# Two sets of retention scratch tiles, and the SSM weights loaded in the SSM pass

### What does this kernel compute?

```python
h = rms_norm(x, norm1_g) * (1 + sc1) + sh1
z = h @ w_in                                   # q, k, v, g, u, gate_r, gate_s: 4608 columns
q, k = rotary(q, pos), rotary(k, pos) * 128 ** -0.5
scores = (q @ k.T) * decay                     # per head (4 heads of 128), chunks of 128 tokens
ret = scores @ v + (q * q_in) @ r              # r is the state before the chunk
r = chunk_decay * r + (k * k_out).T @ v
ret = rms_normalize(ret) * silu(g)
ssm = gelu(s5(u)); ssm = ssm * sigmoid(ssm @ w_glu)
merged = sigmoid(gate_r) * (ret @ w_br) + sigmoid(gate_s) * (ssm @ w_bs)
x = x + gt1 * (merged @ w_out)
h2 = rms_norm(x, norm2_g) * (1 + sc2) + sh2
x = x + gt2 * (relu(h2 @ w_up) ** 2 @ w_down)
```

### Which lines change?

In passR, fifteen scratch tiles and the two tiles `rt` get a second copy, and a tile T uses the set T % 2; every key of theirs carries that index, and the columns of `stat` are separate too. The loads of `winS` and `wglu` (3.5 MB as bf16, in 20 transfers, issued by GpSimd) move from passR to the start of passS, ahead of `wbs` and `wout`. The PSUM banks and the order in which the program lists the operations are the same.

```diff
-        def frontend(xs, xkey, A_, sh_, Akeys, shkeys, hb, hT, junk32, jk=('junk32',), hbk='hb', hTk='hT', part=0):
+        def frontend(xs, xkey, A_, sh_, Akeys, shkeys, hb, hT, junk32, jk=('junk32',), hbk='hb', hTk='hT', part=0, scol=0):
...
+            c0_ = scol
+            k0_, k1_, k2_ = ('stat0', scol), ('stat1', scol), ('rstd', scol)
...
-            winS_pf = AR.alloc_tail([8, 1536], BF16)
-            wglu_pf = AR.alloc_tail([4, 512], BF16)
-            cast_load_rows(winS_pf[:, :, 0:512], w_in, 8, 'winS0', 2048, 2560)
-            cast_load_rows(winS_pf[:, :, 512:1536], w_in, 8, 'winS1', 3584, 4608)
-            cast_load_rows(wglu_pf, w_glu, 4, 'wglu')
...
+            rtB = [AR.alloc([4, 128], F32) for _ in range(2)]
+            dbl = {}
+            for nm_, shp_, dt_ in (('junk32', [D], F32), ('hb', [D], BF16), ('hT', [8, 128], BF16), ('qr', [4, 128], BF16),
+                                   ('kr', [4, 128], BF16), ('kd', [4, 128], BF16), ('vb', [512], BF16), ('sg', [512], F32),
+                                   ('gs', [4, 128], F32), ('qkT', [8, 128], BF16), ('qsT', [4, 128], BF16), ('Pm', [4, 128], BF16),
+                                   ('retf', [4, 128], BF16), ('retT', [4, 128], BF16), ('hbj', [512], BF16)):
+                dbl[nm_] = AR.alloc(shp_, dt_)
+            slot = [dict(junk32=junk32, hb=hb, hT=hT, qr=qr, kr=kr, kd=kd, vb=vb, sg=sg, gs=gs, qkT=qkT, qsT=qsT, Pm=Pm,
+                         retf=retf, retT=retT, hbj=hbj, rt=rt), dict(dbl, rt=rtB)]
...
-                frontend(xs2[sl], ('xs', sl), modR[1], modR[0], [('modA', 1)], [('modA', 0)], hb, hT, junk32)
+                frontend(xs2[sl], ('xs', sl), modR[1], modR[0], [('modA', 1)], [('modA', 0)], hb, hT, junk32,
+                         jk=(('junk32', sl),), hbk=('hb', sl), hTk=('hT', sl), scol=4 * sl)
...
-                op('act', ACP(vb, bank(bv)), [pk(bv)], ['vb'])
-                op('act', ACT(sg, bank(bg), AF.Sigmoid), [pk(bg)], ['sg'])
-                op('dve', TT(gs.rearrange("p h d -> p (h d)"), bank(bg), sg, MUL), [pk(bg), 'sg'], ['gs'])
+                op('act', ACP(vb, bank(bv)), [pk(bv)], [('vb', sl)])
+                op('act', ACT(sg, bank(bg), AF.Sigmoid), [pk(bg)], [('sg', sl)])
+                op('dve', TT(gs.rearrange("p h d -> p (h d)"), bank(bg), sg, MUL), [pk(bg), ('sg', sl)], [('gs', sl)])
...
+            cast_load_rows(winS[:, :, 0:512], w_in, 8, 'winS0', 2048, 2560)
+            cast_load_rows(winS[:, :, 512:1536], w_in, 8, 'winS1', 3584, 4608)
+            cast_load_rows(wglu, w_glu, 4, 'wglu')
             cast_load_rows(wbs, w_bs, 4, 'wbs')
             cast_load_rows(wout, w_out, 8, 'wout')
```

More of the change, by code:

```diff
@@ L493, in load_mod @@
                 dma_load(t_, modd[ty, ix], ('modA', ix))
-        def frontend(xs, xkey, A_, sh_, Akeys, shkeys, hb, hT, junk32, jk=('junk32',), hbk='hb', hTk='hT', part=0):
+        def frontend(xs, xkey, A_, sh_, Akeys, shkeys, hb, hT, junk32, jk=('junk32',), hbk='hb', hTk='hT', part=0, scol=0):
             jk = list(jk)
-            op('act', ACT(hb, xs, AF.Square, accum_out=stat[:, 0:1]), [xkey], [hbk, 'stat0'])
-            op('dve', TS(stat[:, 1:2], stat[:, 0:1], 1.0 / D, EPS, MUL, ADD), ['stat0'], ['stat1'])
-            op('pool', TT(stat[:, 2:3], stat[:, 1:2], nhalf[:, 0:1], ALU.pow), ['stat1', 'nhalf'], ['rstd'])
+            c0_ = scol
+            k0_, k1_, k2_ = ('stat0', scol), ('stat1', scol), ('rstd', scol)
+            op('act', ACT(hb, xs, AF.Square, accum_out=stat[:, c0_:c0_ + 1]), [xkey], [hbk, k0_])
+            op('dve', TS(stat[:, c0_ + 1:c0_ + 2], stat[:, c0_:c0_ + 1], 1.0 / D, EPS, MUL, ADD), [k0_], [k1_])
+            op('pool', TT(stat[:, c0_ + 2:c0_ + 3], stat[:, c0_ + 1:c0_ + 2], nhalf[:, 0:1], ALU.pow), [k1_, 'nhalf'], [k2_])
             if junk32 is None:
@@ L502, in frontend @@
                 jk = [hbk]
-            op('dve', STT(junk32, xs, stat[:, 2:3], A_, MUL, MUL), [xkey, 'rstd'] + list(Akeys), jk)
+            op('dve', STT(junk32, xs, stat[:, c0_ + 2:c0_ + 3], A_, MUL, MUL), [xkey, k2_] + list(Akeys), jk)
             op('dve', TT(hb, junk32, sh_, ADD), jk + list(shkeys), [hbk])
@@ L634, in stA @@
                 sl = T_ % 2
+                (junk32, hb, hT, qr, kr, kd, vb, sg, gs, qkT, qsT, Pm, retf, retT, hbj, rt) = (slot[sl][k_] for k_ in ('junk32', 'hb', 'hT', 'qr', 'kr', 'kd', 'vb', 'sg', 'gs', 'qkT', 'qsT', 'Pm', 'retf', 'retT', 'hbj', 'rt'))
                 if T_ + 1 < NT:
@@ L642, in stA @@
                     pe_group([MM(bank(bb), hT[:, k, :], winR[:, k, bi * 512:(bi + 1) * 512], k == 0, k == 7) for k in range(8)],
-                             ['hT', 'winR0'], [pk(bb)])
+                             [('hT', sl), 'winR0'], [pk(bb)])
                 pbanks[T_] = (bq, bk, bv, bg)
@@ L651, in stA @@
                             fns.append(MM(bank(bb)[:, mi * 128:(mi + 1) * 128], winR[:, k, 2048 + m * 128:2048 + (m + 1) * 128], hT[:, k, :], k == 0, k == 7))
-                    pe_group(fns, ['hT', 'winR1'], [pk(bb)])
+                    pe_group(fns, [('hT', sl), 'winR1'], [pk(bb)])
                     op('act', ACT(sgr2[sl][:, hh * 4:(hh + 1) * 4, :].rearrange("p a b -> p (a b)"), bank(bb), AF.Sigmoid), [pk(bb)], [('sgr', sl, hh)])
@@ L660, in stB1 @@
                 bq, bk, bv, bg = pbanks[T_]
-                for (bb, off, dst, dkey) in ((bq, 0, qr, 'qr'), (bk, 256, kr, 'kr')):
+                for (bb, off, dst, dkey) in ((bq, 0, qr, ('qr', sl)), (bk, 256, kr, ('kr', sl))):
                     src3 = bank(bb).rearrange("p (h d) -> p h d", h=4)
@@ L665, in stB1 @@
                     sp_ = rot[:, off + 192:off + 256].unsqueeze(1).to_broadcast([128, 4, 64])
[L666 to L670, removed]
-                op('act', ACP(vb, bank(bv)), [pk(bv)], ['vb'])
-                op('act', ACT(sg, bank(bg), AF.Sigmoid), [pk(bg)], ['sg'])
-                op('dve', TT(gs.rearrange("p h d -> p (h d)"), bank(bg), sg, MUL), [pk(bg), 'sg'], ['gs'])
+                    op('dve', TT(rt[0], src3, c2, MUL), [pk(bb), rk], [('rt0', sl)])
+                    op('dve', TT(rt[1][:, :, 0:64], src3[:, :, 64:128], sn, MUL), [pk(bb), rk], [('rt1', sl)])
+                    op('dve', TT(rt[1][:, :, 64:128], src3[:, :, 0:64], sp_, MUL), [pk(bb), rk], [('rt1', sl)])
+                    op('pool', TT(dst, rt[0], rt[1], ADD), [('rt0', sl), ('rt1', sl)], [dkey])
+                op('pool', TT(kd, kr, koutp[:, ty, :].unsqueeze(2).to_broadcast([128, 4, 128]), MUL), [('kr', sl), ('koutp', ty)], [('kd', sl)])
+                op('act', ACP(vb, bank(bv)), [pk(bv)], [('vb', sl)])
+                op('act', ACT(sg, bank(bg), AF.Sigmoid), [pk(bg)], [('sg', sl)])
+                op('dve', TT(gs.rearrange("p h d -> p (h d)"), bank(bg), sg, MUL), [pk(bg), ('sg', sl)], [('gs', sl)])
             def stB2(T_):
@@ L680, in stB2 @@
                          [TR(bankbf(bt)[:, (4 + h) * 128:(5 + h) * 128], kr[:, h, :], identb) for h in range(4)],
-                         ['qr', 'kr', 'identb'], [pk(bt)])
-                op('act', ACP(qkT.rearrange("p a b -> p (a b)"), bankbf(bt)), [pk(bt)], ['qkT'])
-                op('pool', TT(qsT, qkT[:, 0:4, :], qinb[:, ty], MUL), ['qkT', ('qinb', ty)], ['qsT'])
+                         [('qr', sl), ('kr', sl), 'identb'], [pk(bt)])
+                op('act', ACP(qkT.rearrange("p a b -> p (a b)"), bankbf(bt)), [pk(bt)], [('qkT', sl)])
+                op('pool', TT(qsT, qkT[:, 0:4, :], qinb[:, ty], MUL), [('qkT', sl), ('qinb', ty)], [('qsT', sl)])
                 bs_ = nb()
                 pe_group([MM(bank(bs_)[:, h * 128:(h + 1) * 128], qkT[:, 4 + h, :], qkT[:, h, :], True, True) for h in range(4)],
-                         ['qkT'], [pk(bs_)])
-                op('dve', TT(Pm, bank(bs_).rearrange("p (h i) -> p h i", h=4), maskT[:, ty], MUL), [pk(bs_), ('maskT', ty)], ['Pm'])
+                         [('qkT', sl)], [pk(bs_)])
+                op('dve', TT(Pm, bank(bs_).rearrange("p (h i) -> p h i", h=4), maskT[:, ty], MUL), [pk(bs_), ('maskT', ty)], [('Pm', sl)])
                 if ty == 0:
@@ L693, in stB2 @@
                         fns.append(MM(bank(bo)[:, h * 128:(h + 1) * 128], qsT[:, h, :], Rb[:, h, :], False, True))
-                    pe_group(fns, ['Pm', 'vb', 'qsT', 'Rb'], [pk(bo)])
+                    pe_group(fns, [('Pm', sl), ('vb', sl), ('qsT', sl), 'Rb'], [pk(bo)])
                     osl = [bank(bo)[:, h * 128:(h + 1) * 128] for h in range(4)]
@@ L699, in stB2 @@
                     pe_group([MM(bank(bos[h])[:, 0:128], Pm[:, h, :], vb[:, h * 128:(h + 1) * 128], True, False) for h in range(4)],
-                             ['Pm', 'vb'], [pk(x) for x in bos])
+                             [('Pm', sl), ('vb', sl)], [pk(x) for x in bos])
                     for b_ in range(16):
@@ L704, in stB2 @@
                         op('act', ACP(R0b[s2], R0f[s2]), [('R0f', s2)], [('R0b', s2)])
```

(22 more changed lines are left out.)

### What did one profiled run look like?

How to read it: one execution, slowest core, us unless ns; L and a number is a source line. 1 busy time by engine, 2 the same in 40 slices (tenths; PEclk the granted TensorE clock), 3 DMA queues, 4 the chain that set the end, 5 groups by cost and what they waited for, 6 DMA issues and landing times.

```text
span 2030.7 us, 35890 instructions; the slowest of 8 cores (2013.3 to 2030.7 us)
## 1 busy us (share of the span) xinstructions
PE 1248.8 (61%) x13835; PEld 916.9 (45%) x13924; DVE 858.6 (42%) x1459; ACT 453.0 (22%) x833; POOL 507.2 (25%) x554
## 2 busy tenths in 40 slices
PE   2344326666666621346666675652319999999996
PEld 1113314544545411344454554541316676677674
DVE  5558014444444322366767667642102233233322
ACT  2000013222222230122332322230102232232221
POOL 3326233333333313233433433314300000000000
PEclk9766568888888755667786777776659999999998
DMA  7883597110111046600110110104990011011100
GB/s 138 145 151 61 156 202 125 32 32 32 32 32 43 6 121 180 126 22 24 41 43 22 43 43 22 64 20 118 167 152 32 32 43 43 22 43 43 43 32 32
DMA packets 100184, 140.24 MB, mean 69 GB/s; under 512 B 24240, under 2 KB 63664, under 8 KB 99888
## 3 DMA queue, kind: packets, MB, share of 16 engines
q1 hardware_dynamic: 67904, 93.62, 15.0%
q0 software_dynamic: 32112, 44.32, 15.0%
HBM read 147.79 MB, written 34.42 MB: 90 GB/s over the span
## 4 chain that ended last, share of the span: by engine, by line
PE 52%; DMA 12%; DVE 11%; issue 8%; POOL 6%; ACT 5%; SPq 3%; another core or an unknown queue 3%; DVEq 0%; ACTq 0%; POOLq 0%
PE PS L434 50%; DVE arena L441 7%; DMA arena<-w_ada 3%; ACT arena L464 3%; DMA arena<-w_in 2%; DMA arena<-sret 2%; POOL arena L474 2%; POOL arena L441 2%; DMA arena<-w_up 2%; PE PS L438 2%; DVE arena L449 2%; ACT arena L457 2%; DVE arena L1187 1%; POOL pers L441 1%
## 5 line engine op out<-in xcount | busy, mean ns | idle before, releaser
L434 PE MATMUL PS<-arena 128*128 128x128 bf16 (+3 forms) x12999 | 1172.5, 254 | 410.7 <-ACT arena L464 110.8
L434 PEld LDWEIGHTS PS<-arena 128*128 128x128 bf16 (+1 forms) x13088 | 852.2, 106 | 726.6 <-issue 498.7
L441 DVE TENSOR_TENSOR arena<-arena 128x512 bf16<-128x512 bf16 (+11 forms) x697 | 421.8, 630 | 271.6 <-ACT arena L457 172.7
L441 POOL TENSOR_TENSOR arena<-arena 128x512 f32<-128x512 f32 (+7 forms) x224 | 302.6, 1354 | 511.7 <-DVE arena L441 295.6
L441 DVE TENSOR_TENSOR arena<-PS,arena 128x512 f32<-128x512 f32 (+2 forms) x275 | 186.2, 688 | 521.4 <-PE PS L434 468.4
L438 PE MATMUL PS<-pers,arena 128*128 128x128 bf16 (+4 forms) x836 | 87.8, 259 | 356.3 <-DVE arena L441 226.7
L457 ACT ACTIVATE arena<-PS 128x512 bf16<-128x512 f32 (+2 forms) x306 | 160.8, 526 | 632.2 <-PE PS L434 629.1
L441 POOL TENSOR_TENSOR pers<-pers 128x1 f32<-128x1 f32 (+1 forms) x85 | 61.2, 720 | 776.8 <-DVE pers L446 776.8
L438 PEld LDWEIGHTS PS<-pers,arena 128*128 128x128 bf16 (+4 forms) x836 | 66.9, 121 | 371.8 <-issue 367.0
L464 ACT COPY arena<-PS 128x1024 bf16<-128x1024 bf16 (+5 forms) x152 | 116.9, 770 | 362.4 <-PE PS L438 337.1
L457 ACT ACTIVATE arena<-arena 128x1024 bf16<-128x1024 f32 (+4 forms) x127 | 108.2, 856 | 240.4 <-DMA arena<-xin 115.4
(11 more groups left out here) (30 smaller groups left out, 150.9 us busy)
## 6 DMA issues: line engine op xcount, KB each, us to landing
arena<-xin SPq DMA_DIRECT2D x34, 512.0 KB, 4.1
arena<-w_ada POOLq DMA_DIRECT2D x96, 128.0 KB, 9.3
x1d<-arena SPq DMA_DIRECT2D x17, 512.0 KB, 2.9
arena<-x1d SPq DMA_DIRECT2D x17, 512.0 KB, 3.4
yout<-arena SPq DMA_DIRECT2D x17, 512.0 KB, 2.8
arena<-modd SPq DMA_DIRECT2D x16, 512.0 KB, 4.7
arena<-sret SPq DMA_DIRECT2D x32, 256.0 KB, 3.6
arena<-w_up POOLq DMA_DIRECT2D x32, 256.0 KB, 34.4
```

Of the source, the lines that this page charges most:

```text
L434: return withcost(lambda e: e.matmul(out, lhsT=lhsT, rhs=rhs, start=start, stop=stop), max(0.06, 0.00042 * fsz(rhs) + 0.005) * (4.0 if rhs ...
L441: return withcost(lambda e: e.tensor_tensor(out=out, in0=in0, in1=in1, op=o), ('tt', fsz(out)))
```

### How fast was the old version?

| | |
|---|---|
| time, median of 2 runs | 2080.82 us (2034.15 and 2127.49) |
| profiled execution: its time | 2032.19 us |
| its span, slowest core (all: 2013.3 to 2030.7) | 2030.7 us |
| granted TensorE clock, mean of the span | 0.787 to 0.791 |
| TensorE busy | 1248.8 us (61%) |
| VectorE, ScalarE, GpSimd busy | 858.6, 453.0, 507.2 us |
| a prompt tile of passR | about 25 us |
| passR; start of passS | 240 to 793 us; 796 us |
| ScalarE ACTIVATE, mostly 128x1024 from SBUF (L457) | 856 ns on the mean |

### What was expected?

The prediction took PSUM bank rotation to keep TensorE's 5.67 us gap and the order in each retention tile. Its terms: 2032 - 8 - 4 + 10 = 2030 us, range 2005 to 2055.

### What happened to the run time?

New time over old: 1.0191, so slower.

The change made the kernel slower: the ratio of its time to that of the kernel before is 1.0191, 95% interval [1.0158, 1.0225], about 39 us on 2032 us. The interval lies clear of 1, and on both sides of 2%. The median of 11 runs is 2080.09 us (2062.32 to 2214.09), that of the kernel before over 10 runs 2034.38 us. In some runs of either kernel (five of the 11, and one of the two behind the 2080.82 us of before) one die ran at a lower clock and took longer, so the ratios compare the others, whose median after the change is 2070.0 us.

A forecast was written before the change was run, and what follows sets the result against it.

The forecast's parts named there:

- -8 us in the tile loop: Retention pass: V's 0.58 us copy, moved early out of the squares, gives back at most 0.5 us a tile over 16 tiles.
- -4 us at the start of the retention pass: First tile of the retention pass: the 3.5 MB prefetch leaves, while TensorE is already busy 14.8 of 20 us; 4 us saved.
- +10 us at the start of the SSM pass: Start of the SSM pass: moved bytes join a full queue and lengthen TensorE's 21.81 us wait for the SSM tables by 10 us.
- about half: SSM pass start: share of the moved bytes' 19 us that the table load, on another queue, would lose; 10 us.
- The 19 us: SSM pass start: time the moved 3.5 MB need at 182 GB/s in a full queue.
- the prefetch's tail: Retention pass start: last part of the winS and wglu loads, drawn at 203 GB/s during the first tile; 4 us.
- a way to 2077 us: Slower case: all 19 us exposed, added issues delaying memsets and table load, input squares in norm chains; 45 us more.
- The first term: Slower case, SSM pass start: all 19 us of the moved bytes are exposed.
- later issues: Slower case, SSM pass: twenty added GpSimd issues, 11 us in all, also delay the memsets and the table load.
- squares in the norm chains: Slower case: freed squares of the input, 0.86 us, land in each of 17 norm chains.
- The third: Slower case: freed squares of the input, 0.86 us each, land in each of 17 norm chains.

### Why was the prediction wrong?

**The forecast.** It was 2030 us, no change, range 2005 to 2055: -8 us in the tile loop, -4 us at the start of the retention pass, +10 us at the start of the SSM pass. The kernel took 1.0191 times as long, about 39 us more. The chance of 0.84 stood on a change within 2%; the interval, 1.0158 to 1.0225, does not decide that, but the time, about 2070 us, lies above the range.

**The main cause: the moved loads, by bytes and by order.** With the loads of winS and wglu moved alone, all scratch single, the ratio was 1.0183. The start of the SSM pass, first memset to first output store, took 104.9 us before, 139.8 after the change and 140.5 with the loads moved alone (medians of eight cores). The loss has two parts that need different cures.

**Part one, 21.9 us: the tables were late.** The forecast let the table load share the bandwidth with the weights and took "about half" of 19 us. That is the term that was mis-sized. (The 19 us are 3.5 MiB taken as MB; 3.67 MB at its 182 GB/s are 20 us.) This stretch has hardly any spare bandwidth: from the first memset until the tables are there, the DMA engines of the slowest cores are at a mean share of 0.94 before and of 1.02 after. On the slowest cores 10.0 MB moved in the 52 us before, 193 GB/s, and 13.7 MB in the 73 us after, 186 GB/s. The 3.66 MB more in 21.5 us more are 170 GB/s, close to the 182 GB/s that the forecast used. So the full time of the bytes was exposed, and not half of it.

Two runs bear on it. With an eighth of the bytes and all the issues the tables came 9.1 us earlier than with the whole loads moved (63.5 against 72.6 us). The other 13.7 us (63.5 against 49.8) did not return: GpSimd's memsets and twenty added issues then held back the other weights, and the DMA share fell to 0.48. So bytes and issues overlap, and taking away the bytes alone does not give back the 20 us. With the memsets put ahead of the weight loads, no byte fewer, the DMA engines paused for 10 us and the tables came 9.6 us later. So sharing does not shorten a queue that is full, and a pause lengthens it. Whether a table load issued ahead of the weights would have come in time stays open; no run did that.

The tables came last although they have a queue of their own. One reason is in the trace: the first four of their 18 loads took 32.93 us to issue, and the rest went out only when the DMA share had fallen to 0.58. It also fits what the Trainium skill states ("DMA: Bandwidth & Descriptors", "Queues, rings and completion order"): a DMA engine takes turns between its queues packet by packet. The DMA view has 637 bytes a packet on the tables' queue, which carries the x tiles and modulation rows too, and 1480 on that of the weights (6.85 MB in 10752 packets, 6.82 MB in 4608). If these are the packets of the turns, equal turns are unequal bytes; no run here isolates it.

**Part two, 13.1 us: the order changed in a pass that the forecast took as fixed.** The forecast said that the order stays, meant the loop of the retention pass, and had no term for a new order in the SSM pass. The list scheduler, which fixes each engine's order from modelled costs, charges a GpSimd load its bytes over 170 kB/us, as if GpSimd were busy for that long: 37 us for the two loads before, 80 us for the five after. In its model the reciprocal root of tile 0, a GpSimd operation behind them, comes so late that VectorE's operations on the SSM tables are listed ahead of tile 0's normalisation. On the chip the issues take 4.4 us for eight, and VectorE stood for 67 us at the table operation with tile 0 behind it. With the modelled cost of those loads cut and nothing else, the stretch from the tables to the first store went from 68.2 back to 55.3 us (55.0 before) and the ratio to 1.0138. The Trainium skill ("TensorE: Matmul & The Clock Gate", "Architectural detail: the array is 16x 32x32, not 1x 128x128") calls the queues of ScalarE and VectorE strict FIFO; this trace agrees, with the 67 us.

**The start of the retention pass: +9.3 us instead of -4.** The forecast took 4 us as the cost of the prefetch's tail. It was no cost: with the loads moved alone the start took 82.5 us, before 81.3. And the second normalisation scratch, for which the forecast had no term here, let the scheduler list the squares of tiles 2 and 3 on ScalarE ahead of tile 0's V copy. The DMA engines were full (share 1.06 in the 6 us up to 302.87), and ScalarE waited 16.6 us for the x of these tiles. With junk32, hb and hT (the scratch of the input normalisation) single again the start took 81.5 us, after the change 90.5, and the ratio was 1.0139. The single buffer had been a brake that kept the static order close to what the DMA could deliver.

**The loop: right in mechanism, near in size.** The forecast held that the gap of TensorE would stay since the next input transpose needs the PSUM bank of the retention output's transpose, and that only the V copy among the squares would go, at most 0.5 us a tile. The gap went from 5.67 to 5.38 us, the order of branch matmuls and transposes stayed, and the period fell by 0.41 us, from 25.16 to 24.75. With the V copy doubled alone it was 24.91 us and the ratio 0.998, so more than half of the gain comes from that copy. That the bank is what holds the gap is read from the code and the order; no run gave passR more banks.

**The other side.** The forecast named a way to 2077 us: all 19 us exposed, later issues, squares in the norm chains. The first term was the true one. The table load was issued 3.7 us later and not 11. The third did not happen: in the loop the input's square stands at 561.23, behind the norm chain that begins at 549.73. What made up the rest, the order of VectorE's queue (13.1 us) and the late start of the retention pass (9.3 us), was in neither sum.

### What carries over to other kernels?

When a load moves from one stage to another, look at the DMA share of the stage that receives it: at a share of 1.0 its bytes can cost their full time, also to a load on another queue (here 3.66 MB and 21.5 us), while in the stage that it left the same bytes may have cost nothing. Count the issues too: they delay what stands behind them in the issuing engine's queue. Where a modelled list scheduler fixes the order, every change of cost or dependency is a change of order in the whole stage: compare the static orders at the stage starts, where loads are slow and the model is furthest off. A second buffer also takes a brake away; double only the tile whose write-after-read is seen in the trace.

### What did the runs show of the hardware that I had not expected?

Issuing slows down when the DMA engines are full: the first four table loads took 14.39 us to issue before the change and 32.93 us after it, and the next one went out at 857.90, when the DMA share had fallen from 1.14 (840.30 to 850.30) to 0.58 (856.30 to 860.30). And tables on a queue of their own did not finish first: in the run with the memsets ahead, the tables took 63 us from their first issue (828.57 to 891.59), with 6.8 MB of weights beside them.
